# The front of an encoder block in another order: tiles ahead of tables, sums on GpSimd, and attention entered without a border

## The chip, the cores and the metric

The kernel runs on all 8 cores of one Trainium2 chip. Each core works on one batch entry of its own, and the cores exchange nothing. The metric is device time in microseconds (us) of the slowest core. A core has five engines with a queue of instructions each: TensorE (PE), VectorE (DVE), ScalarE (ACT), GpSimd (POOL) and SyncE (SP). They run side by side and wait for each other through semaphores, which the kernel sets and awaits by hand. SP issues transfers to one hardware DMA queue (q1), POOL to one software queue (q0), the one that also converts f32 weights to bf16 on the way.

## The reference

One layer of a bidirectional encoder on `x` (8, 2048, 2048). This case is about its first two parts, the input projection and the start of attention:

```python
h = rms_norm(x, g_mix[layer])
proj = h @ w_in[layer]
c_q, c_kv, k_rope, dq, dk, dv = jnp.split(proj, split_pts, axis=-1)

q = (rms_norm(c_q, g_q_lat[layer]) @ w_uq[layer])      # then nope and rope parts, 8 heads
kv = (rms_norm(c_kv, g_kv_lat[layer]) @ w_ukv[layer])
k_rope = apply_rope(k_rope, cos_r, sin_r)
out_mla = mla_attention(q_nope, q_rope, k_nope, k_rope, v_mla)

dq, dk = apply_rope(dq, cos_d, sin_d), apply_rope(dk, cos_d, sin_d)
lam = exp(sum(lambda_q1 * lambda_k1)) - exp(sum(lambda_q2 * lambda_k2)) + lambda_init
o_diff = diff_attention(dq[..., 0, :], dq[..., 1, :], dk[..., 0, :], dk[..., 1, :], dv, lam)
x = x + jnp.concatenate([out_mla, out_diff], axis=-1) @ w_out[layer]
# then cross attention into 256 memory tokens, a SwiGLU feed-forward, a final RMSNorm
```

## The kernel before

`x` comes transposed, as 16 tiles of 128 x 2048 f32 (1 MB): four blocks of 512 tokens (`tb`), four groups of 512 features (`g`) each; tile `a` is block `a // 4`, group `a % 4`. The program has these stages, each written out engine by engine:

**Front** (`pool_s1`, `sp_s1`, `act_s1`, `dve_s1`, `pe_s1`). For every tile, DVE writes `x * g_mix` as bf16 into `hT` (`x_tile`, L462), ACT squares the tile (`square`, L352 for group 0, L355), and DVE adds the squares into `acc4` (L468), which it folds to 512 wide after group 3 (L471, L474, semaphore `x_fold`). PE multiplies seven chunks of projection weights with each block (L637), 16 matmuls a chunk, and after chunk 3 forms the sums of squares over partitions (L645, `xn_mm`). DVE makes `epsx` of them (L533, `x_eps`), and ACT the root `rrow` (L395, L397, `x_r`), for which the column sums of PE ahead of chunk 5 (L628) wait. The latent norms go the same way (`lat_mean` L517, `lat_root` L383 and L385, `lat_norm` L523). After chunk 0 of the next block PE swaps the halves of the rope key (`kr_swap`, L610); it waits for `lat_mean(1)` and for ACT's copy L410. DVE then multiplies and adds the rope key (L544 to L556). The rope tables `cosd`, `sind`, `cosm`, `sinm` (2048 f32 each) are made by DVE (L478 to L482) and ACT (L359, L360) ahead of and between the first tiles. `xs_t` has two buffers, so SP loads tile `a` when tile `a - 2` has been added.

**Projections.** PE makes 64 tiles of `dq` and `dk` (L141), then 32 tiles of `dv` (L707), with the 112 short tiles of the latent up-projections between them. They need the weights `w_uq`, `w_ukv` (L148, loaded by POOL after the fourth `x_fold`, into the place of `xs_t`) and `w_in` 7 and on, which POOL loads behind those. All results are stored in DRAM by SP (L305, L310, L320, L325).

**Border.** `border` makes every engine drain, signal `stage` and wait for all five.

**Attention** (`pool_s3`, `sp_s3`, `pe_s3`, `act_s3`, `dve_s3`). 12 jobs (4 differential heads, 8 latent heads) in units, each of 4 or 8 groups `g`: scores on PE (L958), exponentials on ACT (L1019), values on PE (L986). The results of a unit lie in one of two halves of PSUM, and unit `u` may overwrite its half only when DVE has read unit `u - 2` (`o_free`). DVE's first instruction in attention multiplies `gsub` (L1095), so it waits for that load. SP's order after the border is: job 0, job 1 (four loads of 512 KB and one of 1 MB each), `memT` (2 MB), `gsub`, `s_kr`. POOL clears pads (L878, L880) and then issues ten loads of `w_st`.

```python
            for u, (ji, kind, h, qi, si) in enumerate(units):
                if u == first_unit(ji) and ji >= 1 and ji + 1 < len(jobs):
                    e.wait_ge(pv_done, G0[u])
                    load(ji + 1)
```

After attention come the output projection, cross attention and the feed-forward; the change leaves their instructions alone but for one reused set of semaphores (`st_p` becomes `st_dv`, with counts from 128).

## Time and profile before

| | before |
|---|---|
| median of 3 runs | 4178.1 us |
| the 3 runs | 4327.6, 3795.8, 4178.1 us |
| the profiled execution, its time | 3797.3 us |
| its span on the slowest core | 3795.6 us |
| spans of the 8 cores | 3775.8 to 3795.6 us |
| PE busy | 3525.1 us (93%) |
| ACT busy | 1041.3 us (27%) |
| DVE busy | 943.6 us (25%) |
| POOL busy | 294.4 us (8%) |

The page is of one execution, on the slowest core, and its times are counted from the start of that core's span. PE busy is not PE at its peak: matmul ends are modelled. Where PE stands still, the views say what ended the wait. A time in one stage is read against the other engines and queues of that stage, and not against the averages of this table.

### The profile page before, as it was taken

Reading aid. Unit: us, or ns where it says so; the run is one execution under the profiler, and the core shown is the slowest. Engines: PE = TensorE matmul, PEld = TensorE weight load, DVE = VectorE, ACT = ScalarE, POOL = GpSimd, SP = SyncE. Lnnn points to the kernel's source line nnn. Section 1 sums busy time; section 2 is a strip of 40 time slices with the busy share of each in tenths; the row PEclk is TensorE's granted clock in tenths of the full one; section 3 lists DMA queues with packets and bytes.
Section 4 is the critical chain, followed back from the end, with each engine's and each line's share of the span. In section 5 each row is a group of like instructions: output and inputs, shape, how many; then the busy total and the mean of one; then the engine's idle time right before and its main releaser. Section 6 shows DMA issues by size and latency. Waiting matters only on the chain.

```text
span 3795.6 us, 50426 instructions; the slowest of 8 cores (3775.8 to 3795.6 us)
## 1 busy us (share of the span) xinstructions
PE 3525.1 (93%) x19090; PEld 1756.8 (46%) x19090; DVE 943.6 (25%) x1886; ACT 1041.3 (27%) x1307; POOL 294.4 (8%) x466
## 2 busy tenths in 40 slices
PE   3799998699999997888789999999999999999997
PEld 1344444577755554333334444444444444444443
DVE  4637510343311112333641001100112111110013
ACT  3332222577777762112430000000001000000001
POOL 0000000000000000000440000000000000000000
PEclk8899998899999998899999999999999999999999
DMA  6353434311122218878654344447655645446643
GB/s 154 92 122 89 90 93 118 87 46 47 35 58 57 64 49 188 191 160 221 181 171 86 70 79 77 71 94 158 133 100 137 126 92 102 90 92 143 124 86 109
DMA packets 164859, 406.24 MB, mean 107 GB/s; under 512 B 62352, under 2 KB 79760, under 8 KB 151568
## 3 DMA queue, kind: packets, MB, share of 16 engines
q0 software_dynamic: 57120, 191.00, 29.9%
q1 hardware_dynamic: 107504, 212.02, 17.3%
q8 instruction: 159, 2.61, 0.3%
q14 instruction: 76, 0.62, 0.1%
HBM read 499.30 MB, written 94.63 MB: 156 GB/s over the span
## 4 chain that ended last, share of the span: by engine, by line
PE 84%; DMA 8%; DVE 3%; issue 2%; ACT 1%; SPq 1%; POOL 0%; DVEq 0%; ACTq 0%; POOLq 0%
PE psA L141 39%; PE psA L1692 8%; PE psB L1692 8%; PE psB L986 6%; PE psB L141 5%; DMA s_x<-arena 5%; PE psB L992 4%; PE psA L967 3%; PE psA L966 3%; PE psA L707 3%; PE psA L958 3%; PE psA L637 1%; DMA arena<-s_mix 1%; PE psB L637 1%; SPq L926 1%
## 5 line engine op out<-in xcount | busy, mean ns | idle before, releaser
L141 PE MATMUL psA<-arena 128*128 128x512 bf16 (+1 forms) x6828 | 1484.2, 378 | 4.9 <-DVE arena L1810 3.4
L141 PEld LDWEIGHTS psA<-arena 128*128 128x128 bf16 x6828 | 668.6, 98 | 806.8 <-issue 10.7
L1019 ACT ACTIVATE arena<-psA 128x1024 bf16<-128x1024 f32 x512 | 523.4, 1023 | 232.9 <-PE psA L958 135.4
L141 PE MATMUL psB<-arena 128*128 128x512 bf16 (+1 forms) x1812 | 429.7, 391 | 60.3 <-DVE arena L1497 21.1
L1733 ACT ACTIVATE arena<-psA 128x512 bf16<-128x512 f32 x176 | 105.1, 597 | 1083.5 <-PE psA L141 1083.5
L820 POOL DMA_DIRECT2D arena<-w_st x328 | 173.5, 535 | 2779.8 <-PE psB L141 1146.5
L1766 DVE TENSOR_TENSOR arena<-psA,arena 128x512 bf16<-128x512 f32 x176 | 121.8, 692 | 1059.8 <-PE psA L141 1053.8
L141 PEld LDWEIGHTS psB<-arena 128*128 128x128 bf16 x1812 | 180.1, 101 | 292.9 <-issue 109.5
L1692 PE MATMUL psA<-arena 128*128 128x512 bf16 x1408 | 312.5, 379 | 2.7 <-DVE arena L1766 2.7
L1692 PE MATMUL psB<-arena 128*128 128x512 bf16 x1408 | 312.5, 379 | 0.0
L986 PE MATMUL psB<-arena 128*128 128x257 bf16 x2048 | 273.1, 276 | 39.7 <-DVEq L1043 27.0
L986 PEld LDWEIGHTS psB<-arena 128*128 128x128 bf16 x2048 | 185.9, 98 | 106.1 <-issue 72.6
L1692 PEld LDWEIGHTS psA<-arena 128*128 128x128 bf16 x1408 | 137.6, 98 | 169.6 <-issue 4.2
L1692 PEld LDWEIGHTS psB<-arena 128*128 128x128 bf16 x1408 | 137.8, 98 | 166.1
L1752 ACT ACTIVATE arena<-arena 128x512 f32<-128x512 f32 x64 | 40.3, 630 | 575.1 <-DVE arena L1810 575.1
L967 PE MATMUL psA<-arena 128*128 128x512 bf16 x512 | 194.0, 379 | 0.0
L966 PE MATMUL psA<-arena 128*128 128x512 bf16 x512 | 194.0, 379 | 0.0
L958 PE MATMUL psA<-arena 128*128 128x256 bf16 x1024 | 156.6, 277 | 12.9 <-DMA arena<-s_qkd 12.9
L992 PEld LDWEIGHTS psB<-arena 128*128 128x128 bf16 x2048 | 119.9, 96 | 100.0 <-issue 99.4
L992 PE MATMUL psB<-arena 128*128 128x129 bf16 x2048 | 157.0, 218 | 1.8 <-ACT arena L1019 1.1
L1810 DVE TENSOR_TENSOR arena<-psA,arena 128x512 f32<-128x512 f32 x32 | 22.0, 687 | 519.0 <-PE psA L1692 519.0
L637 PE MATMUL psA<-arena 128*128 128x512 bf16 x256 | 68.0, 431 | 64.1 <-DVE arena L462 59.3
(160 smaller groups left out, 1964.0 us busy)
## 6 DMA issues: line engine op xcount, KB each, us to landing
arena<-w_st POOLq DMA_DIRECT2D x328, 512.0 KB, 8.8
arena<-s_x SPq DMA_DIRECT2D x40, 1024.0 KB, 12.2
s_x<-arena SPq DMA_DIRECT2D x24, 1024.0 KB, 9.0
arena<-xT SPq DMA_DIRECT2D x16, 1024.0 KB, 4.9
arena<-xT SPq DMA_DIRECT2D x32, 512.0 KB, 6.2
s_x<-arena SPq DMA_DIRECT2D x32, 512.0 KB, 9.3
yT<-arena SPq DMA_DIRECT2D x16, 1024.0 KB, 4.2
arena<-w_in POOLq DMA_DIRECT2D x62, 256.0 KB, 6.4
```

The costliest lines, as they stand in the source:

```text
L141: last = e.matmul(out=out, lhsT=lhs(c), rhs=rhs(c), start=c == 0, stop=c == n - 1)
L637: m = e.matmul(out=bank(ch), lhsT=wcol(ch)[:, c, :], rhs=hT[:, c, tsl], start=c == 0, stop=c == 15)
L707: m = e.matmul(out=bank(i % 3), lhsT=hT[:, c, t * 128:(t + 1) * 128], rhs=wval(w + c // 4)[:, c % 4, :], start=c == 0, stop=c == 15)
L820: e.dma_start(out=ring[q % NR][:, c0:c0 + 2048], in_=w_st[stream[q]][:, c0:c0 + 2048]).then_inc(ld_ring[q % NR], 16)
L958: i = e.matmul(out=psA[:, c0 + j * 256:c0 + (j + 1) * 256], lhsT=k_[:, si, kt * 128:(kt + 1) * 128], rhs=q_[:, si, qi * 256:(qi + 1) * 256 ...
L966: e.matmul(out=b, lhsT=k_[:, 0, ksl], rhs=q_[:, 0, qsl], start=True, stop=False)
L967: i = e.matmul(out=b, lhsT=krz[h % 2][:, ksl], rhs=q_[:, 1, qsl], start=False, stop=True)
L986: i = e.matmul(out=o_bank(u, qc), lhsT=P[:, j * 256 + qc * 128:j * 256 + (qc + 1) * 128], rhs=vb[ji % 2][:, kt, 0:257], start=kt == 0, sto ...
L992: i = e.matmul(out=o_bank(u, qc), lhsT=P[:, j * 512 + qc * 128:j * 512 + (qc + 1) * 128], rhs=vb[ji % 2][:, kt, 128:257], start=kt == 0 an ...
L1019: e.activation(out=PT[g % 3], in_=psA[:, b0 * 512:(b0 + 2) * 512], func=AF.Exp, scale=scale).then_inc(p_done, 1)
L1692: m = e.matmul(out=d_bank(dc, tbp), lhsT=wd_view(blk)[:, f - f0, dc * 128:(dc + 1) * 128], rhs=actT[:, f, tbp * 512:(tbp + 1) * 512], star ...
L1766: e.tensor_tensor(out=actT[:, f, tk * 512:(tk + 1) * 512], in0=bank(2 * (k % 2) + 1), in1=sgb[k % 2], op=ALU.mult).then_inc(act_done, 1)
```

## The change

1. **Order of the front.** The four tiles of block 0 come first on DVE and ACT, then both tables, `cosm`/`sinm` first. The `lambda` loads and their arithmetic move from the start into blocks 1 and 2. `cf` and `pos` are loaded behind tile 2. Where ACT squared tiles `4tb+4` and `4tb+5` ahead of the four latent squares, it now squares them after the second and the fourth of these.
2. **Sums on POOL.** The additions of the squares and the two folds move from DVE to POOL (`x_sums`).
3. **Four tile buffers** for tiles 0 to 11: two new ones lie in the part of `hT` that block 3 fills, so tile 12 waits for the sums of block 2, and tiles 12 to 15 use two buffers.
4. **Arena laid out anew**, so that the rope tables lie where job 0's buffers (`qb[0]`, `kb[0]`, `vb[0]`) are. SP loads job 0 during the `dv` tiles (`load_job0` at i = 66 and i = 86).
5. **No border.** In its place each engine waits for what it overwrites: PE for the last copies, SP for `dv_mm`, `up_mm` and its stores, POOL for `dv_mm`, `up_mm` and the stores.
6. **Four buffers** instead of two for the stored value tiles (`vst`, `s_vst`).

```diff
-        xs_t = [AR.f32(4, 512) for _ in range(2)]
+        xs_t = [AR.f32(2048) for _ in range(2)]
...
+        xs_t = [v.rearrange("p (c t) -> p c t", c=8) for v in xs_t] + [hT[:, 8 * k:8 * k + 8, 1536:2048].bitcast(F32) for k in range(2)]
+        def xs_buf(a):
+            return a % 4 if a < 12 else a % 2
...
+        def x_sums(e, tb):
+            for g in range(1, 4):
+                a = 4 * tb + g
+                e.wait_ge(x_sq, a + 1)
+                if g > 1:
+                    e.wait_ge(x_add, 3 * tb + g - 1)
+                sums = acc4.rearrange("p (c t) -> p c t", c=8)
+                e.tensor_tensor(out=sums, in0=sums, in1=xs(a), op=ALU.add).then_inc(x_add, 1)
+            e.wait_ge(x_add, 3 * tb + 3)
+            e.tensor_tensor(out=acc4[:, 0:1024], in0=acc4[:, 0:1024], in1=acc4[:, 1024:2048], op=ALU.add).then_inc(pool_own, 1)
+            e.wait_ge(pool_own, tb + 1)
+            if tb:
+                e.wait_ge(col_mm, tb)
+            e.tensor_tensor(out=accr, in0=acc4[:, 0:512], in1=acc4[:, 512:1024], op=ALU.add).then_inc(x_fold, 1)
...
+            for tb in range(4):
+                x_sums(e, tb)
             e.wait_ge(x_fold, 4)
             load_w(e, wuq, wview(w_uq, 0, 4, 0, 1536), ld_wl)
...
+                if i == 66:
+                    load_job0(e, "qk")
+                if i == 86:
+                    load_job0(e, "v")
...
+            for a_ in range(4):
+                square(a_)
+            table(0, cosm, sinm)
+            table(1, cosd, sind)
...
-                if tb < 3:
-                    square(4 * tb + 4)
-                    square(4 * tb + 5)
                 for ch in range(4):
                     lat_square(ch)
+                    if tb < 3 and ch in (1, 3):
+                        square(4 * tb + 4 + ch // 2)
...
-                if g:
-                    e.wait_ge(x_sq, a + 1)
-                    e.wait_ge(x_add, 3 * tb + g - 1)
-                    e.tensor_tensor(out=acc4, in0=acc4, in1=xt.rearrange("p c t -> p (c t)"), op=ALU.add).then_inc(x_add, 1)
...
+            for a_ in range(4):
+                x_tile(a_)
+            e.wait_ge(ld_pos, 32)
             step(e.tensor_copy(out=posf, in_=posi))
+            table(1, cosm, sinm)
             table(0, cosd, sind)
-            x_tile(0)
-            x_tile(1)
-            table(1, cosm, sinm)
-            x_tile(2)
-            x_tile(3)
...
-            load(0)
+            e.wait_ge(dv_mm, 32)
+            e.wait_ge(up_mm, UP_V)
             load(1)
             e.dma_start(out=memf, in_=memT).then_inc(ld_mem, 16)
             e.dma_start(out=gsub, in_=gsub_d.partition_broadcast(128)).then_inc(ld_gsub, 16)
...
-            e.wait_ge(pads, 4)
+            e.wait_ge(dv_cp, 32)
+            e.wait_ge(up_cp, cp_n(UP_V - 1))
+            e.wait_ge(qk_done, 64)
+            e.wait_ge(up_rd, 16)
             scores(0)
...
             def _(e):
                 pe_s1(e)
-                border(e)
                 pe_s3(e)
```

Three places in the order of the instructions. The first is DVE at the start of the front: before, from the cast of the positions to the first sum. L496 is the cast, L478 to L482 one table, L462 a tile's multiplications, L468 a sum.

```order
L496 CAST arena<-arena 128x2048 [waits ld_pos]
L478 TENSOR_SCALAR arena<-arena,cf_sb 128x2048 [waits dve_own]
L479 TENSOR_SCALAR arena<-arena 128x2048 [waits dve_own]
L480 TENSOR_SCALAR arena<-arena 128x2048 [waits dve_own]
L481 TENSOR_TENSOR arena<-arena 128x2048 [waits dve_own]
L482 SCALAR_TENSOR_TENSOR arena<-arena 128x2048 [waits dve_own]
L462 TENSOR_SCALAR arena<-arena,cols_sb 128x512 [waits ld_xs0]
L462 TENSOR_SCALAR arena<-arena,cols_sb 128x512 x3
L462 TENSOR_SCALAR arena<-arena,cols_sb 128x512 [waits ld_xs1]
L462 TENSOR_SCALAR arena<-arena,cols_sb 128x512 x3
L468 TENSOR_TENSOR arena<-arena 128x2048 [waits x_sq,x_add]
```

The same place now, from the second tile on (L498 is a tile's multiplications, L519 the cast, L504 to L508 the first table):

```order
L498 TENSOR_SCALAR arena<-arena,cols_sb 128x512 [waits ld_xs1]
L498 TENSOR_SCALAR arena<-arena,cols_sb 128x512 x3
L498 TENSOR_SCALAR arena<-arena,cols_sb 128x512 [waits ld_xs2]
L498 TENSOR_SCALAR arena<-arena,cols_sb 128x512 x3
L498 TENSOR_SCALAR arena<-arena,cols_sb 128x512 [waits ld_xs3]
L498 TENSOR_SCALAR arena<-arena,cols_sb 128x512 x3
L519 CAST arena<-arena 128x2048 [waits ld_pos]
L504 TENSOR_SCALAR arena<-arena,cf_sb 128x2048 [waits dve_own]
L505 TENSOR_SCALAR arena<-arena 128x2048 [waits dve_own]
L506 TENSOR_SCALAR arena<-arena 128x2048 [waits dve_own]
L507 TENSOR_TENSOR arena<-arena 128x2048 [waits dve_own]
L508 SCALAR_TENSOR_TENSOR arena<-arena 128x2048 [waits dve_own]
```

All four tiles now stand ahead of the cast and of both tables, and no sum stands on DVE. The second place is POOL between the first weights and those of the up-projections, before:

```order
L270 DMA arena<-w_in 128x1024 x8
L274 DMA cb_sb<-cb 128x512
L270 DMA arena<-w_in 128x1024 x6
L148 DMA arena<-w_uq 128x2x1536 [waits x_fold]
L148 DMA arena<-w_uq 128x2x1536
```

and now, at the last of the four blocks' sums (L275 an addition, L277 and L281 the folds):

```order
L275 TENSOR_TENSOR arena<-arena 128x2048 [waits x_sq]
L275 TENSOR_TENSOR arena<-arena 128x2048 [waits x_sq,x_add] x2
L277 TENSOR_TENSOR arena<-arena 128x1024 [waits x_add]
L281 TENSOR_TENSOR arena<-arena 128x512 [waits pool_own,col_mm]
L148 DMA arena<-w_uq 128x2x1536 [waits x_fold]
L148 DMA arena<-w_uq 128x2x1536
L148 DMA arena<-w_ukv 128x2x2048
```

POOL's weight loads stand behind its own sums. The third place is SP from the last stores of the projections on (L310 and L325 store values; L914 to L916 load a job; L927 loads `gsub`), before:

```order
L325 DMA s_vm<-arena 128x4x128 [waits up_cp]
L914 DMA arena<-s_qkd 128x2048 [waits st_kr,st_qk0,st_dv0,st_up0,st_vm0,st_qk1,st_dv1,st_up1,st_vm1,stage]
L915 DMA arena<-s_qkd 128x2048
L914 DMA arena<-s_qkd 128x2048
L915 DMA arena<-s_qkd 128x2048
L916 DMA arena<-s_vd 128x16x256
L914 DMA arena<-s_qkd 128x2048
L915 DMA arena<-s_qkd 128x2048
L914 DMA arena<-s_qkd 128x2048
L915 DMA arena<-s_qkd 128x2048
L916 DMA arena<-s_vd 128x16x256
L926 DMA arena<-memT 128x4096
```

and now (L958 to L960 load a job, L971 `memT`, L972 `gsub`):

```order
L358 DMA s_vm<-arena 128x4x128 [waits up_cp]
L958 DMA arena<-s_qkd 128x2048 [waits st_kr,st_qk0,st_up0,st_qk1,st_up1,st_dv0,st_vm0,st_dv1,st_vm1,st_dv2,st_vm2,st_dv3,st_vm3,dv_mm,up_mm]
L959 DMA arena<-s_qkd 128x2048
L958 DMA arena<-s_qkd 128x2048
L959 DMA arena<-s_qkd 128x2048
L960 DMA arena<-s_vd 128x16x256
L971 DMA arena<-memT 128x4096
L972 DMA arena<-gsub 128x256
```

One job is gone from in front of `memT` and `gsub`; the other job and `memT` still stand there.

## Rows read from the trace of the kernel before

**Rows 1.** Busy time in two stretches: PE, PEld, DVE, ACT, POOL; clock, DMA share, GB/s

```profile
0.00:208.00 208.00, 124.69 (x517) 54.13 (x518) 114.24 (x157) 72.01 (x83) 17.88 (x36) 0.89 0.54 125
632.00:692.00 60.00, 15.86 (x106) 11.47 (x107) 1.75 (x8) 10.77 (x12) 9.22 (x14) 0.64 0.96 232
```

**Rows 2.** Waits, 560 to 700 us: engine and releaser, us in total, times, longest

```profile
DVE arena L1095 <- DMA arena<-gsub: 182.8, 1, 182.8
...
PE psB L986 <- DVEq L1043: 27.0, 1, 27.0
...
PE psA L958 <- DMA arena<-s_qkd: 12.9, 1, 12.9
```

**Rows 3.** Timeline across the border: start, length in us, engine, what; wait before it

```profile
634.93 0.33 SPq L914 DMA_DIRECT2D arena<-s_qkd  x1
...
636.87 0.72 SPq L916 DMA_DIRECT2D arena<-s_vd  x1
...
639.75 5.29 POOL L820 DMA_DIRECT2D arena<-w_st  x10 [0.54 <-POOL arena L880]
...
646.46 0.58 SPq L916 DMA_DIRECT2D arena<-s_vd  x1
...
650.98 1.88 PE L986 MATMUL psB<-arena 128*128 128x257 bf16 x8 [4.44 <-DMA arena<-s_vd]
...
689.60 0.29 DVE L1095 TENSOR_SCALAR arena<-arena 128x256 f32<-128x256 f32 x1 [182.79 <-DMA arena<-gsub]
...
691.64 1.88 PE L986 MATMUL psB<-arena 128*128 128x257 bf16 x8 [27.03 <-DVEq L1043]
```

**Rows 4.** DMA issues, 634.9 to 637.5 us (job 0): KB each, median us to landing

```profile
arena<-s_vd SPq DMA_DIRECT2D x1, 1024.0 KB, 13.9
```

**Rows 5.** DMA issues, 637.6 to 671 us (job 1 and behind)

```profile
arena<-s_vd SPq DMA_DIRECT2D x1, 1024.0 KB, 29.4
```

**Rows 6.** Timeline, start of the front: DVE, ACT and PE up to the first root

```profile
24.36 1.23 DVE L496 CAST arena<-arena 128x2048 f32<-128x2048 int32 x1 [3.01 <-DMA arena<-pos]
...
34.38 1.67 DVE L462 TENSOR_SCALAR arena<-arena,cols_sb 128x512 bf16<-128x512 f32 x4
...
36.33 1.68 DVE L462 TENSOR_SCALAR arena<-arena,cols_sb 128x512 bf16<-128x512 f32 x4 [0.28 <-DMA arena<-xT]
...
54.45 1.91 ACT L359 ACTIVATE arena<-arena 128x2048 f32<-128x2048 f32 x1 [11.21 <-DVE arena L482]
...
78.33 2.04 ACT L377 ACTIVATE arena<-psA 128x512 bf16<-128x512 f32 x4
...
81.57 1.28 ACT L395 ACT_TABLE_LOAD   x1 [1.20 <-DVE arena L533]
...
84.42 1.02 PE L628 MATMUL psB<-ones_f,arena 128*128 128x1 f32 x8 [1.98 <-ACT arena L397]
```

**Rows 7.** Waits of PE, 100 to 208 us

```profile
PE psB L610 <- DVE arena L517: 15.7, 3, 5.4
```

**Rows 8.** Timeline, last handover between blocks and start of the projections

```profile
171.93 1.91 ACT L355 ACTIVATE arena<-arena 128x2048 f32<-128x2048 f32 x1 [4.50 <-DVE arena L462]
...
179.06 1.42 POOL L148 DMA_DIRECT2D arena<-w_uq  x2 [169.44 <-DVE arena L474]
...
179.25 0.58 PE L610 MATMUL psB<-arena,cb_sb 128*128 128x512 bf16 x1 [5.13 <-DVE arena L517]
...
207.64 3.61 PE L141 MATMUL psA<-arena 128*128 128x512 bf16 x16 [1.53 <-DVE arena L523]
```

**Rows 9.** DMA issues, 181.1 to 182.5 us (`w_in` 7)

```profile
arena<-w_in POOLq DMA_DIRECT2D x2, 256.0 KB, 21.8
```

**Rows 10.** All additions of POOL at L894: ns min/median/max, first and last start

```profile
L894 POOL TENSOR_TENSOR arena<-arena x60: 1258/1270/1543, 1799.1 to 1944.4; 128x512 f32<-128x512 f32 x60
```

**Rows 11.** All of DVE's L1562 (two operands in SBUF), the same columns

```profile
L1562 DVE SCALAR_TENSOR_TENSOR arena<-arena,cols_sb x64: 739/745/2047, 1841.2 to 2037.8; 128x512 bf16<-128x512 f32 x64
```

More of the change, by code:

```diff
@@ L193, in build_program @@
         rrow = [AR.f32(512) for _ in range(2)]
+        AR.off = mark
+        stg = [AR.bf(S) for _ in range(2)]
+        o_cq = AR.off
+        cq = AR.bf(4, S)
+        AR.off = o_cq
+        posi = AR.f32(S).bitcast(I32)
+        posf = AR.f32(S)
+        wring = [AR.bf(2048) for _ in range(NW)]
+        mark = AR.off
         epsx = AR.f32(512)
@@ L225, in build_program @@
         dv_mm, dv_cp = sem("dv_mm"), sem("dv_cp")
-        st_dv = [sem("st_dv0"), sem("st_dv1")]
+        st_dv = [sem(f"st_dv{k}") for k in range(4)]
         ld_wl = sem("ld_wl")
@@ L229, in build_program @@
         st_up = [sem("st_up0"), sem("st_up1")]
-        st_vm = [sem("st_vm0"), sem("st_vm1")]
+        st_vm = [sem(f"st_vm{k}") for k in range(4)]
         NWB = 31
@@ L559, in dve_s1 @@
             e.wait_ge(lat_n, 8)
+            e.wait_ge(lam_exp, 2)
+            step(e.tensor_tensor(out=sm[:, 7:8], in0=sm[:, 6:7], in1=sm[:, 5:6], op=ALU.subtract))
+            own.done(e.tensor_scalar(out=sm[:, NEGLAM:NEGLAM + 1], in0=sm[:, 7:8], scalar1=-0.2, scalar2=None, op0=ALU.add))
             def turn(i):
@@ L825, in build_program @@
         VW = 260
-        qb = [AR.bf(2, S) for _ in range(2)]
-        kb = [AR.bf(2, S) for _ in range(2)]
-        vb = [AR.bf(16, VW) for _ in range(2)]
+        assert AR.off >= o_tab
+        qb, kb, vb = [], [], []
+        for k in range(2):
+            qb.append(AR.bf(2, S))
+            kb.append(AR.bf(2, S))
+            vb.append(AR.bf(16, VW))
+            assert k or AR.off <= end_tab
         krz = [AR.bf(S) for _ in range(2)]
@@ L1571, in build_program @@
         ld_p = [sem(f"ld_p{k}") for k in range(4)]
-        st_p = [sem(f"st_p{k}") for k in range(4)]
+        st_p, st_p0 = st_dv, 128
         ld_x3 = [sem("ld_x3_0"), sem("ld_x3_1")]
```

213 lines of the change are left out of this document (111 added, 102 removed).

## The prediction

> **What bounds the kernel now.** I read the page first (PE is busy 93% of the span), then the busy time by stretches, to find where PE is not. Two stretches touch the change. In the first 208 us PE works 124.7 us, so 83 are open; in the 60 us from 632 to 692 it works 15.9, so 44 are open [rows 1]. Between them the projections keep PE full, and the change adds nothing there that PE waits for.
>
> The waits of 560 to 700 us, read next, split the 44: 12.9 us for job 0's queries and keys, 27.0 for `o_free`, that is for DVE, and 4.4 for job 0's values between them [rows 2, 3]. DVE itself waits for the landing of `gsub`. So there are two stalls in a row, and only the first is the border's. The timeline shows it: projections end near 632, loads start at 634.93, values start at 650.98, two units run, then PE stands until 691.64, 2.0 us after DVE's first instruction at 689.60 [rows 3]. `gsub` stands behind 8 MB on SP's queue (two jobs of 3, `memT` of 2), and POOL's ten `w_st` loads, issued at 639.75, share the DMA engines (busy share 0.96) [rows 1, 3].
>
> In the front I followed three waits. (1) PE's first root: DVE makes cast and one table in 10.0 us (24.36 to 34.38) before it touches a tile, then the second table (8.7, the same less the cast), and PE gets `x_r` at 84.42 [rows 6]. (2) At each handover between blocks `kr_swap` waits about 5.2 us for `lat_mean(1)`, which stands behind the sum and both folds on DVE: 15.7 us in three [rows 7]. (3) At the end, POOL issues `w_uq` at 179.06, just after the fourth fold, and `w_in` 7, issued behind it at 181.1 to 182.5, lands 21.8 us later, at about 203.6; PE wants it at 207.64 [rows 8, 9]. That slack is 4.0 us, a transfer hidden today by little.
>
> **The change part by part.**
>
> *Tiles ahead of tables.* The fourth tile must land first. On SP's queue positions landed by 24.36 and tile 1 at 36.3, with tile 0 between them: 6 us per MB while both queues load [rows 6]. Five MB (tiles 0 to 3, positions) at that pace from about 2 us give 32; I bound it by 27 and 38. Then DVE: tile 1.7, cast 1.2, two tables 17.4, so angles ready at 52.3. POOL now adds beside it. Its 512-wide addition takes 1.27 us [rows 10], so 2048 wide is estimated at four times that, 5.1, with folds of 2.5 and 1.3: 9.0 us for the last addition and both folds. Do these hold up DVE? L1562, with both operands in SBUF, takes 0.745 us and at worst 2.047, longer by 1.30, one whole POOL addition; POOL's own worst is longer by 0.27 [rows 10, 11]. So one waits for the other's full length. I charge DVE all 9.0: 61.3. No row shows the tile multiplications beside POOL; 0 and 9 bound this.
>
> The Trainium skill says the same as a rule (page "SBUF — State Buffer", section "Who interferes with whom"): VectorE and GpSimd lock a shared port pair for a whole instruction, also against VectorE's two-port modes. By it the 9.0 stands; without it x_r would come 9 us sooner. The skill's GPSIMD Engine Reference ("3.1 Elementwise") gives 4.5 us for the 2048-wide f32 addition; by that price each block's last fold would come about 0.6 to 1 us sooner.
>
> Behind the angles ACT has two sines of 1.9, four latent squares 2.0, two tile squares of 1.9, and from table load to root 2.9 (81.57 to 84.42): 12.5, so `x_r` comes at 73.8 against 84.42 [rows 6, 8]. Gain 10.6, taken as 11. (DVE's two tiles and `epsx`, 4.1 us, lie beside ACT's 9.7.) `lambda` moves to blocks 1 and 2, under 2 us on engines that are waiting: nothing.
>
> *Sums to POOL, handovers.* `lat_mean(1)` no longer stands behind sums. Next late is ACT's copy, behind the last tile square: square 171.93 to 173.84, copy about 0.6 (a latent square takes 0.5 [rows 6]), so the swap starts at 174.5, not 179.25 [rows 8]: 4.75 gained per handover. Two count fully: 9.5. Against it, at the next root: POOL's addition and folds end 9.2 us behind the swap, DVE then still has one rope-key operation and `epsx` (0.7 each, as L1562 in rows 11) and two tiles (1.7 each [rows 6]), 14.0 in all. PE is there in 11 (48 matmuls, at 3.6 for 16 [rows 8]) and has 3.6 of chunk 4 as cover, but ACT's square of the second tile (1.9) and the root (1.5) come between: about 2.7 lost, in blocks 1 and 2: 5.4 back. Bounds 0 and 9. The folds themselves are on time (9.2 against 11).
>
> *The last handover.* In the same coordinates the fourth fold ends at 174.5 + 9.2 = 183.7 instead of 178.6, because POOL takes 9.0 us behind the last square where DVE takes 4.7. `w_in` 7 lands 25.0 after the fold (203.6 less 178.6), so at 208.7. PE would be ready at 207.64 - 4.75 = 202.9. So the third gain turns into a wait for weights of about 6 us, and the projections start 1.1 later than today in that frame. Front in all: -11 - 9.5 + 5.4 + 1.1 = **-14**. Bounds: 27 gained (tile early, no lock, addition short), 5 lost.
>
> *New buffers for tiles, and tile 12's wait for block 2's sums:* tiles 1 to 11 load a tile or two earlier; tile 15 waits for POOL's addition of tile 13 and still lands about when DVE asks. Nothing either way.
>
> *Job 0 loaded during the `dv` tiles.* Five issues on SP, about 0.4 us each (the first is 0.33 [rows 3]), and 3 MB, in a stretch where stores have four buffers now. Nothing on PE.
>
> *No border.* Attention starts when the last copies are done, about 632.8 instead of waiting 12.9 + 4.4 [rows 2, 3]; two units (13.6 us, from 650.98 to 691.64 - 27.03) then take PE to 646 or 648, where it waits for `gsub` as before. So those 17 us are worth nothing by themselves. What counts is how much sooner `gsub` lands. SP's queue still starts near 634.9, after the last stores, but with 3 MB less ahead. Before, job 0's values landed at 636.87 + 13.9 = 650.8 and job 1's at 646.46 + 29.4 = 675.9, so job 1 cost 25.1 us of shared queue; `gsub` landed just before 689.60 [rows 3, 4, 5]. Taking job 1 out of 689.5 gives 664.4. Job 0 was ahead of POOL's loads of 639.75; POOL now starts about 4 us sooner (its memsets, from 634.93 on before, run during the last stores), so job 1 shares a little: +2. `gsub` at 666.5, 23.0 sooner. Bounds: 15 (all of job 1 at the shared pace, as before) and 29 (job 1 as fast as job 0, and `memT` ahead of part of `w_st`). Taken: **-23**, since the new head of the queue stands where job 0 stood.
>
> *Sum.* The profiled execution took 3797.3, its span 3795.6. 3797.3 - 14 - 23 = **3760 us**. The median of the three runs shown is 4178, far above; the lowest of them, 3795.8, is the profiled one's equal. The sum belongs to that level, and so does the predicted time.
>
> **The rivals.**
>
> *Front in full* (0.15): the lock costs nothing and additions are shorter. Then -27 in front: 3797 - 27 - 23 = 3747. For it: DVE has gaps in each block. Against it: the 2.047 of rows 11.
>
> *Second stall gone* (0.10): `gsub` lands before the two units end, because SP's queue runs nearly alone. Then attention gains all 44 of rows 1: 3797 - 14 - 44 = 3739. For it: job 0's pace (3 MB from 634.93 to 650.8). Against it: 5 MB at even that pace end at 661, not 646.
>
> *Front moves to POOL* (0.15): the addition costs about 8 rather than 5.1 us. Each microsecond more is 1.75 per block with the folds, so five later per block; after slack of 2 that is 3 in three blocks and 5 at the last fold, so the front gains nothing: 3774 to 3785. For it: operands now in 256-element pieces, DVE in between.
>
> *Slower than before* (0.05): the same mechanism decides the sign where it eats 37 us, at about 8 us per microsecond of addition: from about 10 us an addition. At 12 it gives 3797 - 37 + 8 x 7 = 3816. Against it: four short additions cannot cost more than 5.1 unless the port is lost to DVE each time.
>
> The move of job 0's load does what it says under all of these; that it brings nothing by itself is part of the forecast (0.55).
>
> **How the numbers follow.** Forecast 3760. The range, 3735 to 3788, leaves out the slower case, and the joint case of the first two rivals (3726). A change under 2% (76 us) is about what a measurement of this kernel cannot tell from none. Over 2% faster needs under 3721: everything at once, 0.05. Over 2% slower needs over 3873: 0.03. Within: 0.92.
>
> **What would show it.** Right: PE's first attention matmul 1 to 2 us after its last projection; then one stall of about 20 us ended by DVE, whose L1095-like instruction waits for `gsub`, landing about 32 us after SP's first load of job 1; handovers without a wait for `lat_mean`; PE's first projection waiting for `w_in` or `w_ukv`; DVE tile or table operations stretched by POOL. Wrong: no stall after the two units (second rival); POOL additions away from 5.1; `x_fold` as PE's releaser (third); a fourth tile well off 32 us; a new wait in the `dv` tiles.

## The result and the profile after

| | before | changed |
|---|---|---|
| median of 20 runs each, on one chip | 3953.0 us | 3792.1 us |
| lowest of them | 3789.1 us | 3783.4 us |
| ratio, with its 95% interval | | 0.9969 (0.9959 to 0.9980) |
| span of the profiled execution | 3795.6 us | 3788.9 us |
| spans of the 8 cores | 3775.8 to 3795.6 us | 3770.5 to 3788.9 us |
| DVE / POOL busy | 943.6 / 294.4 us | 929.1 / 366.3 us |

In some executions the cores of one die run at a lower granted clock and the time is some per cent longer, which lifts the median of before; the ratio and all means below leave such executions and cores out. 0.3% of 3797 is 12 us, about a third of the 37 that I forecast, and 3792 us lies 4 above the range given (3735 to 3788).

How the 12 us come about is told by stretches. The means over the cores are of the moments named:

| moment, mean over 8 cores | before | changed | difference |
|---|---|---|---|
| ScalarE's copy behind the first projection | 207.9 us | 216.3 us | +8.4 |
| last copy of a value | 628.4 | 636.6 | +8.2 |
| DVE's first use of `gsub` | 686.6 | 676.7 | -9.9 |
| end of the last exponential of the attention | 1407.5 | 1397.3 | -10.2 |

So the front lost 8 us where I had it gain 14, and the border half gave 18 (58.3 us from last copy to `gsub` before, 40.1 after) where I had it give 23. The DVE timeline of the changed kernel shows the front's loss (columns as in [rows 6]; `L498` is the tile multiplication, `L519` the cast of the positions):

```profile
9.02 1.67 DVE L498 TENSOR_SCALAR arena<-arena,cols_sb 128x512 bf16<-128x512 f32 x4 [7.43 <-DMA arena<-xT]
15.94 1.67 DVE L498 TENSOR_SCALAR arena<-arena,cols_sb 128x512 bf16<-128x512 f32 x4 [5.25 <-DMA arena<-xT]
30.49 1.67 DVE L498 TENSOR_SCALAR arena<-arena,cols_sb 128x512 bf16<-128x512 f32 x4 [12.88 <-DMA arena<-xT]
50.99 1.67 DVE L498 TENSOR_SCALAR arena<-arena,cols_sb 128x512 bf16<-128x512 f32 x4 [18.83 <-DMA arena<-xT]
52.58 1.22 DVE L519 CAST arena<-arena 128x2048 f32<-128x2048 int32 x1
...
54.88 4.68 POOL L275 TENSOR_TENSOR arena<-arena 128x2048 f32<-128x2048 f32 x1 [16.01 <-ACT arena L389]
55.30 5.34 DVE L505 TENSOR_SCALAR arena<-arena 128x2048 f32<-128x2048 f32 x1
59.70 3.14 POOL L277 TENSOR_TENSOR arena<-arena 128x1024 f32<-128x1024 f32 x1
...
70.91 1.23 DVE L505 TENSOR_SCALAR arena<-arena 128x2048 f32<-128x2048 f32 x1
...
90.57 1.84 PE L653 MATMUL psB<-ones_f,arena 128*128 128x1 f32 x8 [20.45 <-ACT arena L425]
```

The first two tiles come 7 us apart, the third 14.5 us behind the second, and the fourth, with the positions between, at 51 instead of my 32. Behind it `L505` takes 5.34 us beside an addition of POOL and 1.23 without one: the lock that I charged. The first root lets PE's `L653` start at 90.57, against 84.42 in [rows 6]; in the mean over the cores it is 91.2 against 81.9, 9.3 us later.

At the handovers the wait for DVE of [rows 7] is gone, and the swaps stand 34.4 and 34.2 us apart where they had stood some 36.6 apart. At the last one the new wait is longer than forecast, and the group behind it takes 6.13 us against the 3.61 of [rows 8]. Its granted clock, from 211.4 to 217.5 us, is 0.58 in the mean, mostly the lower of the two levels (1.2 GHz), behind a standstill of 10.20 us; in the kernel before it was 1.00, behind one of 1.53 us:

```profile
142.97 0.38 PE L636 MATMUL psB<-arena,cb_sb 128*128 128x512 bf16 x1 [0.46 <-ACT arena L442]
...
177.15 0.38 PE L636 MATMUL psB<-arena,cb_sb 128*128 128x512 bf16 x1 [0.46 <-ACT arena L442]
...
184.11 1.47 POOL L281 TENSOR_TENSOR arena<-arena 128x512 f32<-128x512 f32 x1 [0.20 <-POOL arena L277]
...
211.41 6.13 PE L141 MATMUL psA<-arena 128*128 128x512 bf16 x16 [10.20 <-DMA arena<-w_in]
```

At the border two of the three rows of [rows 2] are gone and the third is as long as before; the rest is as forecast there (PE's first scores 1.4 us behind the last copy, SP's first load of job 1 at 642.20):

```profile
DVE arena L1162 <- DMA arena<-gsub: 166.6, 1, 166.6
...
PE psB L1049 <- DVEq L1110: 28.3, 1, 28.3
```

```profile
640.38 1.03 PE L1019 MATMUL psA<-arena 128*128 128x256 bf16 x8 [1.36 <-ACT arena L482]
...
642.20 0.33 SPq L958 DMA_DIRECT2D arena<-s_qkd  x1
...
643.16 5.30 POOL L847 DMA_DIRECT2D arena<-w_st  x10
...
645.45 14.19 SPq L971 DMA_DIRECT2D arena<-memT  x1
```

### The profile page after: what moved, and what is told of

It reads as the page before. It is cut to its first block, busy times and chain, and to the rows that moved or that the text cites. A ratio compares the mean times of both kernels' runs of the same rounds, so it can differ in the third digit from the quotient of the medians.

```text
span 3788.9 us, 50440 instructions; the slowest of 8 cores (3770.5 to 3788.9 us)
## 1 busy us (share of the span) xinstructions
PE 3514.6 (93%) x19090; PEld 1753.5 (46%) x19090; DVE 929.1 (25%) x1866; ACT 1040.9 (27%) x1306; POOL 366.3 (10%) x486
## 4 chain that ended last, share of the span: by engine, by line
PE 82%; DMA 9%; DVE 3%; issue 2%; ACT 1%; SPq 1%; POOL 1%; DVEq 0%; ACTq 0%; POOLq 0%
PE psA L141 39%; PE psA L1760 8%; PE psB L1760 8%; PE psB L1049 6%; PE psB L141 5%; DMA s_x<-arena 5%; PE psB L1055 4%; PE psA L734 3%; PE psA L1028 3%; PE psA L1027 3%; PE psA L1019 3%; DMA arena<-xT 2%; DMA arena<-s_mix 1%; DMA arena<-w_in 1%; POOL arena L938 1%
## 5 line engine op out<-in xcount | busy, mean ns | idle before, releaser
L141 PE MATMUL psA<-arena 128*128 128x512 bf16 (+1 forms) x6828 | 1487.3, 379 | 13.6 <-DMA arena<-w_in 10.2
L141 PEld LDWEIGHTS psA<-arena 128*128 128x128 bf16 x6828 | 669.4, 98 | 817.8 <-issue 23.2
L1760 PE MATMUL psA<-arena 128*128 128x512 bf16 x1408 | 312.5, 379 | 2.7 <-DVE arena L1834 2.7
L1049 PE MATMUL psB<-arena 128*128 128x257 bf16 x2048 | 270.5, 274 | 37.4 <-DVEq L1110 28.3
L1820 ACT ACTIVATE arena<-arena 128x512 f32<-128x512 f32 x64 | 40.4, 631 | 575.0 <-DVE arena L1878 575.0
L1028 PE MATMUL psA<-arena 128*128 128x512 bf16 x512 | 194.0, 379 | 0.0
L1027 PE MATMUL psA<-arena 128*128 128x512 bf16 x512 | 194.0, 379 | 0.0
L734 PE MATMUL psA<-arena 128*128 128x512 bf16 x512 | 117.9, 384 | 4.3 <-DMA arena<-w_in 4.3
```

The costliest lines, as they stand in the source:

```text
L141: last = e.matmul(out=out, lhsT=lhs(c), rhs=rhs(c), start=c == 0, stop=c == n - 1)
L734: m = e.matmul(out=bank(i % 3), lhsT=hT[:, c, t * 128:(t + 1) * 128], rhs=wval(w + c // 4)[:, c % 4, :], start=c == 0, stop=c == 15)
L1027: e.matmul(out=b, lhsT=k_[:, 0, ksl], rhs=q_[:, 0, qsl], start=True, stop=False)
L1028: i = e.matmul(out=b, lhsT=krz[h % 2][:, ksl], rhs=q_[:, 1, qsl], start=False, stop=True)
L1049: i = e.matmul(out=o_bank(u, qc), lhsT=P[:, j * 256 + qc * 128:j * 256 + (qc + 1) * 128], rhs=vb[ji % 2][:, kt, 0:257], start=kt == 0, sto ...
L1760: m = e.matmul(out=d_bank(dc, tbp), lhsT=wd_view(blk)[:, f - f0, dc * 128:(dc + 1) * 128], rhs=actT[:, f, tbp * 512:(tbp + 1) * 512], star ...
```

## The experiments

All are edits of the changed kernel, timed beside the kernel before. The moments are means over four to eight cores of the profiled execution.

| run | ratio to before (95% interval) | first projection | last copy to `gsub` | end of attention |
|---|---|---|---|---|
| before | 1 | 207.9 us | 58.3 us | 1407.5 us |
| changed kernel | 0.9969 (0.9959, 0.9980) | 216.3 | 40.1 | 1397.3 |
| third and fourth tile in plain rows | 0.9941 (0.9917, 0.9965) | 197.0 | 39.5 | 1378.1 |
| plain rows, and positions behind the tiles | 0.9953 (0.9921, 0.9985) | 195.6 | 39.5 | 1376.2 |
| plain rows alone, sums on VectorE | 0.9920 (0.9884, 0.9957) | 199.8 | 39.1 | 1380.7 |
| positions behind the tiles alone | 0.9998 (0.9969, 1.0026) | 213.5 | 40.2 | 1395.1 |
| `w_in` 7 early | 0.9934 (0.9911, 0.9958) | 207.1 | 40.4 | 1390.7 |
| border half alone | 0.9965 (0.9951, 0.9979) | 208.7 | 38.5 | 1387.2 |
| border put back | 0.9991 (0.9969, 1.0013) | 214.9 | 35.3 | 1390.6 |
| job 0's load put back | 1.0031 (1.0005, 1.0057) | 217.0 | 65.3 | 1423.9 |
| `w_st` held for `gsub` | 0.9950 (0.9916, 0.9984) | 215.6 | 24.4 | 1381.6 |
| `gsub` first | 0.9918 (0.9893, 0.9943) | 216.1 | 9.1 | 1374.1 |
| plain rows, `gsub` first, `w_in` 7 early | 0.9820 (0.9779, 0.9861) | 187.1 | 9.3 | 1348.1 |
| that, and `w_in` 3 to 6 held | 0.9873 (0.9856, 0.9890) | 196.4 | 9.1 | 1356.4 |

The ratios tell the large effects; for edits of under 10 us the intervals overlap, and only the moments of the traces can tell them. Five rows run the same front (changed kernel, border put back, job 0's load put back, `w_st` held, `gsub` first), and their first projections lie between 214.9 and 217.0 us: a difference of 2 us in that column can be scatter.

**1. Where the fourth tile's delay comes from.** The new buffers 2 and 3 are the last 512 columns of `hT`, so a partition's row of 8 KB falls into eight pieces. The first run gives the block's third and fourth tile plain rows:

```
-        xs_t = [... for v in xs_t] + [hT[:, 8 * k:8 * k + 8, 1536:2048].bitcast(F32) for k in range(2)]
+        xs_first = [arena_t[:, o:o + 4096].bitcast(F32).rearrange("p (c t) -> p c t", c=8) for o in (end0, end0 + 4096)]
+        xs_t = [... for v in xs_t] + xs_first + [hT[:, 8 * k:8 * k + 8, 1536:2048].bitcast(F32) for k in range(2)]
```

> The changed kernel, but the third and fourth tile of x (the first block's) are loaded into plain 8 KB rows of the arena (where ckv and the row roots will lie) instead of the last 512 columns of hT, where one partition's row falls into eight pieces of 1 KB. Nothing else moves. Theory A (the pieces make the fourth tile late: it landed at 50.9 us where the forecast had 32, each of these two taking 14.5 and 12.5 us): the queue's packets fall by about 1,800, the third tile lands near 23 us and the fourth near 38, tables and sums follow 12 us sooner, end of the front about 10 us sooner, 3782 us against the changed kernel's 3792. Theory B (what holds the front back is the port that VectorE and GpSimd share, x sums beside the tables): the landing moves, but the first root of x's row follows by less than 4 us, 3789 to 3792.

DVE's timeline in this version, core 5, and the hardware queue's row of the page (packets, MB, share of 16 engines) in the changed kernel and in this one:

```profile
8.23 1.68 DVE L501 TENSOR_SCALAR arena<-arena,cols_sb 128x512 bf16<-128x512 f32 x4 [6.64 <-DMA arena<-xT]
14.76 1.68 DVE L501 TENSOR_SCALAR arena<-arena,cols_sb 128x512 bf16<-128x512 f32 x4 [4.85 <-DMA arena<-xT]
22.14 2.41 DVE L501 TENSOR_SCALAR arena<-arena,cols_sb 128x512 bf16<-128x512 f32 x4 [5.71 <-DMA arena<-xT]
33.09 1.67 DVE L501 TENSOR_SCALAR arena<-arena,cols_sb 128x512 bf16<-128x512 f32 x4 [8.54 <-DMA arena<-xT]
...
72.65 1.84 PE L656 MATMUL psB<-ones_f,arena 128*128 128x1 f32 x8 [19.40 <-ACT arena L428]
```

```profile
q1 hardware_dynamic: 112880, 212.02, 17.4%
```

```profile
q1 hardware_dynamic: 111088, 212.02, 17.2%
```

The kernel before moved the same bytes on this queue in 107,504 packets. The changed kernel has 5,376 more, 896 for each of six tiles in pieces (128 rows, eight pieces for one); 1,792, two tiles' worth, are gone here. The fourth tile now lands at 33.0 (32 was forecast), the root moves from 90.57 to 72.65, the first projection by 19.3 us. Theory A; the gain was larger than its 10 to 12, as I had counted with 38 for the tile. Against before the front is then 10.9 us sooner, near my -14.

The positions on the queue behind the tiles, with and without the plain rows, are the cross-check:

```
-                if a == 2:
+                if a == 3:
                     e.dma_start(out=cf[:], in_=cf_d).then_inc(ld_pos, 16)
```

> The changed kernel with cf and the positions loaded behind the fourth tile instead of ahead of it. Theory A (each of the two tiles in pieces costs the queue 12 to 14 us wherever it stands): the fourth tile lands near 43 instead of 50.9, the positions behind it near 51, the cast waits for them, and the tables end where they ended, the first long group within 2 us of the changed kernel's, 3790 to 3793. Rival B (the slot of the positions is what made the fourth tile late): the tables end 6 to 8 us sooner, 3785.

> Third and fourth tile in plain rows, and cf and the positions behind the fourth tile. With both in plain rows the fourth tile would land near 24 and the positions near 30, so VectorE has its four tiles done by 27 and waits 3 us for the positions: tables end 2 to 3 us sooner than with the plain rows alone, first long group 194 to 197 us. Theory of a mere rate (bytes ahead decide): these numbers. Rival: no change, since the cast then waits for the positions as long as the fourth tile had waited.

DVE's timeline, first with the pieces (core 4), then with plain rows (core 7):

```profile
30.51 1.67 DVE L498 TENSOR_SCALAR arena<-arena,cols_sb 128x512 bf16<-128x512 f32 x4 [13.12 <-DMA arena<-xT]
47.45 1.68 DVE L498 TENSOR_SCALAR arena<-arena,cols_sb 128x512 bf16<-128x512 f32 x4 [15.26 <-DMA arena<-xT]
49.97 1.23 DVE L519 CAST arena<-arena 128x2048 f32<-128x2048 int32 x1 [0.85 <-DMA arena<-pos]
```

```profile
19.25 7.50 DVE L501 TENSOR_SCALAR arena<-arena,cols_sb 128x512 bf16<-128x512 f32 x8 [2.00 <-DMA arena<-xT]
30.88 2.08 DVE L522 CAST arena<-arena 128x2048 f32<-128x2048 int32 x1 [4.14 <-DMA arena<-pos]
```

With pieces, and nothing between them, the two tiles still take 14.8 us (behind the second, at 15.72) and 16.9; the positions behind come 2.5 us after the last. So the positions' slot is not the main cause: without it the tile came only 3.5 us sooner. This pair is also the fairest price of the pieces, as nothing but the rows differs: from landing to landing, in the mean over eight cores, the two tiles take 15.4 and 16.2 us in pieces and 3.8 and 4.6 in plain rows. With plain rows both tiles are done with the multiplications by 26.8, but the cast waits for the positions, and what is left (the tables end 0.7 us sooner, 2 to 3 expected) is taken by POOL's additions, which now fall on the multiplications (7.50 us for two tiles, 3.3 when alone) and the cast (2.08 for 1.22).

Why do pieces cost so much: each by itself, or only beside the loads of `w_in`? Three runs hold `w_in` on POOL until the fourth tile has landed (`e.wait_ge(ld_xs[3], 16)` ahead of the rest of the loads): in pieces from `w_in` 3 on, in pieces from `w_in` 1 on, and in plain rows from `w_in` 1 on.

> The changed kernel (third and fourth tile in pieces of 1 KB), with GpSimd holding w_in 3 to 6 until the fourth tile has landed. Theory A (a piece costs the queue by itself, whatever loads beside it; as in the plain version, where this hold moved the fourth tile by about 1 us): third tile near 30 us, fourth at 47 to 51. Theory B (the pieces lose because the two queues take turns packet by packet, and SP's packets are then an eighth of the size; without packets of w_in beside them they run as fast as plain ones): the tiles come 6 to 8 us apart once w_in 0 to 2 are through, the fourth at 35 to 42.

> The same with only w_in 0 and cb ahead of the hold, so that SP's queue runs nearly alone from about 10 us on. Theory A: third tile at 28 or later, fourth at 45 or later. Theory B: third tile near 20, fourth near 27 to 30. TensorE gets its weights late either way, so the time of the whole says nothing of the two.

> The version with third and fourth tile in plain rows, with only w_in 0 and cb ahead of the hold: the reference for the run before. If rows of 8 KB run at SP's own pace once alone, 3 to 4 us per MB, the fourth tile lands near 22 to 24 instead of 31 to 33 us. If theory B holds, the version in pieces comes within 4 us of it; if A, 18 us or more behind it.

DVE's timeline, third and fourth tile, on core 5 of each in this order (the second tile's multiplications start at 16.41, 15.66 and 15.91):

```profile
28.86 1.67 DVE L501 TENSOR_SCALAR arena<-arena,cols_sb 128x512 bf16<-128x512 f32 x4 [10.78 <-DMA arena<-xT]
35.51 1.67 DVE L501 TENSOR_SCALAR arena<-arena,cols_sb 128x512 bf16<-128x512 f32 x4 [4.98 <-DMA arena<-xT]
```

```profile
20.48 1.67 DVE L500 TENSOR_SCALAR arena<-arena,cols_sb 128x512 bf16<-128x512 f32 x4 [3.14 <-DMA arena<-xT]
29.46 1.67 DVE L500 TENSOR_SCALAR arena<-arena,cols_sb 128x512 bf16<-128x512 f32 x4 [7.31 <-DMA arena<-xT]
```

```profile
20.73 1.67 DVE L503 TENSOR_SCALAR arena<-arena,cols_sb 128x512 bf16<-128x512 f32 x4 [3.15 <-DMA arena<-xT]
28.30 1.68 DVE L503 TENSOR_SCALAR arena<-arena,cols_sb 128x512 bf16<-128x512 f32 x4 [5.89 <-DMA arena<-xT]
```

Theory B. With `w_in` 1 to 6 out of the way the third tile in pieces comes 4.8 us behind the second, like the plain one, and the fourth, with the positions between, 1.2 us behind the plain one (in the mean 5.2 us for 3.9, and 0.8). In the first run the third tile, beside `w_in` 0 to 2, still takes 12.5 us, and positions and fourth tile together 6.6 once those are through. A piece by itself costs little; beside the casting loads it costs the queue its share of the engines.

The packets of the two queues show how. First the changed kernel from 17 to 30 us (core 5), then the run with plain rows and the positions behind, from 16 to 26 us (core 7); q0 is POOL's queue, q1 SP's, with packets, MB and share of the engines:

```profile
q0 software_dynamic: 935, 1.65, 81.0%
q1 hardware_dynamic: 930, 0.87, 27.3%
```

```profile
q1 hardware_dynamic: 431, 2.09, 61.3%
q0 software_dynamic: 434, 0.66, 44.1%
```

While both queues have work they move equal numbers of packets, whatever these hold; on the eight cores of the changed kernel the two counts differ by 5 at most, of 751 to 935. So SP's queue gets the smaller part of the bytes when its packets are pieces, and the larger part when they are plain rows. The Trainium skill's page "DMA: Bandwidth & Descriptors", section "Queues, rings and completion order", says that each DMA engine takes turns between the queues that have work for it, a packet at a time; by that a queue whose packets hold an eighth of the bytes gets the smaller part, and the equal counts agree with it. Of the time of the whole the three runs with a hold (one to three executions each) say nothing: with the weights held, the first root comes at 77.6 us in plain rows where it came at 70.7 without a hold (means).

**2. The shared port.** The sums back on VectorE, on top of plain rows (`x_sums` gone from POOL, the addition and the folds again in `x_tile`, and ScalarE's squares in the order of before):

> The version with the third and fourth tile in plain rows (whose front ran its first long group 19.5 us sooner than the changed kernel's), with the sums of x put back on VectorE and ScalarE's order in the blocks as before. Theory A (GpSimd's sums beside the tables and the roots cost VectorE what the forecast said, 9.0 us at the tables and 5.4 at the roots, but save VectorE 8 to 9 us of work in each of the three next blocks): tables end some 5 us sooner, VectorE's additions add 2.1 us a tile, the period of the blocks goes from 34.5 to 36 to 38 us and the first long group comes 0 to 3 us later than with the sums on GpSimd, but w_in 7 comes sooner, so within 3 us of it in all. Rival B (the shared port is the larger loss): the first long group comes 5 us or more sooner than with the sums on GpSimd.

The first projection came at 199.8 us instead of 197.0. Theory A in the sum, though not in the parts: the tables end no sooner (VectorE does its own addition and folds, 4.2 us and a wait of 2.2 for the square ahead of them, where it had lost 7 to the lock), and the swaps are 37.1 and 36.7 us apart on core 1, against 34.4 and 34.2, with `lat_mean` back as their releaser:

```profile
PE psB L649 <- DVE arena L544: 15.4, 3, 5.1
```

So for the front moving the sums is worth 2.8 us, little more than scatter: the four cores behind each mean lie between 193.1 and 199.4 us and between 198.0 and 201.8, and the ratios (0.9941 and 0.9920) do not confirm a gain. What the runs do show is that the lock did not cost more than the move saved; a loss of 5 us or more, rival B, did not come.

How dear the lock gets is shown best by a run meant for something else, `w_in` 3 to 6 held on POOL until the fourth tile has landed (on top of the version of the last table row but one):

```
-            for w in range(1, 7):
-                load(w)
+            load(1)
+            load(2)
+            e.wait_ge(ld_xs[3], 16)
+            for w in range(3, 7):
+                load(w)
```

> The version with three edits (tiles in plain rows, gsub first, w_in 7 early: 3740 us), and GpSimd holding w_in 3 to 6 until the fourth tile of x has landed. Theory A (the casting w_in loads share the engines with the x tiles at the start): the fourth tile lands near 22 instead of 30, tables and every swap 6 to 8 us sooner, first long group at 180, 3732 us. Rival B: w_in 4 to 6, now later, hold TensorE's first block by as much, or GpSimd's late sums do; within 3 us of 3740 or slower.

Timeline of its core 5, DVE and POOL:

```profile
29.82 1.67 DVE L506 TENSOR_SCALAR arena<-arena,cols_sb 128x512 bf16<-128x512 f32 x4 [8.96 <-DMA arena<-xT]
30.25 8.14 POOL L299 DMA_DIRECT2D arena<-w_in  x8 [24.85 <-DMA arena<-xT]
...
36.79 8.29 DVE L515 TENSOR_TENSOR arena<-arena 128x2048 f32<-128x2048 f32 x1
38.38 17.58 POOL L278 TENSOR_TENSOR arena<-arena 128x2048 f32<-128x2048 f32 x3
62.63 2.29 DVE L515 TENSOR_TENSOR arena<-arena 128x2048 f32<-128x2048 f32 x1
65.03 2.29 DVE L516 SCALAR_TENSOR_TENSOR arena<-arena 128x2048 f32<-128x2048 f32 x1
```

Theory A fell. The tile lands at 29.7 on this core, in the mean only 0.2 us sooner than without the hold (30.5 for 30.7), far from the 22 expected, and the front is 9 us later. POOL's eight issues (8.14 us) push all three additions and the folds onto the tables. One subtraction takes 8.29 us where it takes 2.29 alone, and cast to second table end 35.9 us (31.41 to 67.3), where the work alone is 18.6: 17.3 us lost beside 22.8 of POOL's. Rival B, by its second reason.

**3. The last handover.** POOL issues `w_in` 7 between the last addition and the folds, and PE waits for `w_uq` and `w_ukv` at the first short tile:

```
+            if tb == 3:
+                load(7)
             e.wait_ge(x_add, 3 * tb + 3)
```

> The changed kernel, with GpSimd issuing w_in 7 between the last addition and the two folds of the fourth block, ahead of w_uq and w_ukv instead of behind them, and TensorE waiting for w_uq and w_ukv at the first short tile. Theory A (the 10.2 us that TensorE waits for w_in 7 and the cold group behind it are lost): w_in 7 lands by 195, the first long group starts at 201, the first short tile waits up to 4 us for w_ukv, the values end 8 to 11 us sooner, 3782. Rival B: w_uq and w_ukv, now behind, hold the first short tile as long as w_in 7 held the long one; within 3 us of the changed kernel.

Timeline of its core 5:

```profile
181.96 1.11 POOL L296 DMA_DIRECT2D arena<-w_in  x2
...
185.65 1.47 POOL L283 TENSOR_TENSOR arena<-arena 128x512 f32<-128x512 f32 x1 [0.21 <-POOL arena L279]
...
203.62 3.61 PE L141 MATMUL psA<-arena 128*128 128x512 bf16 x16 [1.53 <-DVE arena L539]
...
209.95 1.87 PE L141 MATMUL psA<-arena 128*128 128x512 bf16 x4 [2.51 <-DMA arena<-w_ukv]
```

Theory A: the wait for weights is gone, the group runs at 3.61 us, and PE waits 2.5 us at the first short tile instead. Mean over the cores, the first copy is 9.2 us sooner and the last value's copy 7.2.

**4. The border half, taken apart.** First that half alone, with the front in the order of before:

> The border half of the change alone: job 0 loaded during the values, no border, the new arena, four buffers for the values' stores, but the front in the order of before (tables first, two buffers for x, sums of x on VectorE). Theory A (the new front loses 8.4 us up to the first long group, and the border half gives 18): 3784 to 3786 us, that is 18 us under before and 6 to 9 under the changed kernel, its first long group at 208 us as before. Rival B (the new front's loss is covered later, the gsub wait being bound to SP's queue): same as the changed kernel within 2 us, 3792.

It has its first projection at 208.7, as before, `gsub` 38.5 us behind the last copy, and ends the attention 20.3 us under before and 10.1 under the changed kernel. By its trace this is theory A: as built, the new front was a loss. The two timed ratios (0.9965 and 0.9969) do not tell these versions apart. Then, from the changed kernel, the border put back alone, and job 0's load put back alone (its five issues just ahead of `load(1)`):

> The changed kernel with the border put back between the values and the attention (all five engines drain and wait for each other), job 0 still loaded during the values. Theory A (the border itself costs nothing, since the scores stop for gsub behind it in any case and SP gets to its loads no sooner without it): same within 3 us, 3792 to 3795. Rival B: SP's five loads, memT's and gsub's wait for the values' stores again, the stop ends 8 to 12 us later, 3800 to 3804.

> The changed kernel, no border, but job 0's five loads are issued behind the values again, ahead of job 1's. Theory A (what the border half gave is only that 5 loads less stand ahead of gsub in SP's queue, the scores wait for gsub): the first scores wait for job 0 some 10 us, gsub lands 16 to 20 us later, 698 instead of 680, and the kernel ends 16 to 20 us later, 3808 to 3812. Rival B (the gain is mostly the border's and the values' stores'): gsub lands less than 8 us later, 3800 or less.

Waits between 600 and 712 us with job 0's load put back (core 6):

```profile
PE psB L1047 <- DVEq L1108: 26.6, 1, 26.6
PE psA L1017 <- DMA arena<-s_qkd: 20.7, 1, 20.7
```

From the last copy to `gsub` it is 65.3 us without border and without the early load, 40.1 with the early load. So the early load is worth 25.2 (16 to 20 expected); without it this version is slower than the kernel before (1.0031). Taking away the border costs 4.8 us (40.1 against 35.3). The kernel before gives a second figure, 7.0 (65.3 against 58.3), but it has another front and another arena too, which count as well: the border half alone has 38.5 where the changed kernel has 40.1. The border was no stop: it was about 5 us of help. The time of the run with the border back (0.9991) is not resolved from the changed kernel's, and its trace ends the attention 6.7 us sooner, 1.4 of them there by the first projection, where the code is the same; the rival's loss of 8 to 12 us is in neither its `gsub` nor its attention. What the border does is to keep POOL's casting `w_st` loads behind SP's: on core 5 of both they start 4.2 us after SP's first load with it (643.87 and 639.62) and 1.0 us after without (643.16 and 642.20). The same delay, taken further, was tried by itself:

```
+            e.wait_ge(ld_gsub, 16)
             pool_stream(e, 0, 22 + NR)
```

> The changed kernel, with GpSimd holding the whole w_st stream until gsub has landed. Theory A (gsub's landing, 37 us behind SP's first issue, is the queue's pace while the casting w_st loads move half of the bytes beside it; without the border they start with SP's own and take 3 to 7 us from it): gsub lands 14 to 20 us sooner, 660 to 665, and the attention ends that much sooner; w_st is not wanted before its first use in the memory's keys, where a new wait may give some back; 3772 to 3780. Rival B (gsub waits in SP's queue only, whatever GpSimd moves): gsub at 676 to 680, 3792.

> The changed kernel with one line moved: SP loads gsub ahead of job 1's five loads instead of behind them and memT. Theory A (the 28 us stop of the scores after the values is the wait for gsub and nothing else): gsub lands near 650 instead of 680, the stop of 28.3 us shrinks below 3 us, and the kernel ends some 25 us sooner, 3767 us. Rival B: another load takes its place, job 1's, memT's or the w_st stream's next in the same queues, and over half of the 25 us comes back before the attention ends: 3780 or more.

Waits of 600 to 712 us, first with `w_st` held (core 5), then with `gsub` first (core 7):

```profile
DVE arena L1163 <- DMA arena<-gsub: 150.2, 1, 150.2
...
POOL arena L847 <- DMA arena<-gsub: 20.2, 1, 20.2
...
PE psB L1050 <- DVEq L1111: 11.6, 1, 11.6
```

```profile
DVE arena L1162 <- DMA arena<-gsub: 134.3, 1, 134.3
...
PE psB L1049 <- DVEq L1110: 4.6, 1, 4.6
```

With `w_st` held, `gsub` comes 15.7 us sooner against the last copy, the stop shrinks from 28.3 to 11.6, and the attention ends 15.7 us sooner. With its load ahead of job 1's it comes 31.0 sooner, the stop shrinks to 4.6 (under 3 expected), and the attention ends 23.2 sooner: no other load took its place, so rival B fell.

**5. The three edits together.**

> Three edits together: third and fourth tile in plain rows, gsub's load ahead of job 1's, w_in 7 ahead of the folds. If they add up: 17 to 19 us (the tiles), 25 to 28 (gsub), 8 to 11 (w_in 7) under the changed kernel, 3736 to 3742 us, ratio to before 0.983 to 0.985. Rival: with the scores no longer stopped, job 1's or memT's load is late and gives 10 us back, 3750.

They add up: 3740.2 us in the median of six runs, the ratio 0.982 (0.978 to 0.986), by the ratios 1.5% under the changed kernel; the attention ends 49.2 us sooner, where the three edits by themselves gave 19.2, 23.2 and 6.6. The interval has 0.98 in it, so whether this version is 2% faster than the kernel before is not settled. The first projection starts on time, at 187.1 in the mean, and `gsub` is there 9.3 us behind the last copy. This version is faster than both kernels.

## Why the prediction missed

**The step that failed** is the first: "Five MB (tiles 0 to 3, positions) at that pace from about 2 us give 32; I bound it by 27 and 38." The pace of 6 us per MB was read from plain rows beside `w_in`, and it holds for plain rows beside `w_in` only; tiles 2 and 3 went into pieces, and beside `w_in` they took 14 to 17 us each, as the two queues took turns by the packet. The tile landed at 50.9, 19 us late, beyond the bound. The diff showed the pieces (`hT[:, 8 * k:8 * k + 8, 1536:2048]`), and I had listed them under the third rival, as a price for the addition, not for the load. With plain rows the tile lands at 33.0. Nearly all of the front's miss is this one term. In the mean the first root came 9.3 us later where I had it 11 sooner, and everything behind it gained 0.9 where I had 3: 20 of the 22 us stand at the root. The changed kernel with plain rows, whose front is 19 us shorter, is inside my range.

**Term by term.** *Lock at the tables*: 9.0 charged; 25.6 us from cast to second table's end (52.58 to 78.2) against 18.6 alone, so 7.0. *Angles to root*: 12.5 forecast, 12.4 measured (78.2 to 90.57). *First root*: forecast 11 sooner; it came 6 later on the two cores shown and 9.3 in the mean, as core 0 of before (84.42), from which I worked, is 2.5 behind its mean; in plain rows it is 11.2 sooner in the mean (70.7). *POOL's addition*: 5.1 estimated, 4.5 measured (it ran at 4.49 to 4.68 us). The 4.5 of the Trainium skill's GPSIMD Engine Reference ("3.1 Elementwise"), which I had set beside my estimate, agrees with these rows. Four 512-wide instructions of 1.27 make 5.08 us, 0.58 more than one of 2048; so by an estimate from these two widths 0.19 us of each instruction does not grow with the width, and I had counted it four times for once. *Handovers*: net 1.9 and 2.7 us in the means (swaps 36.3 and 36.9 us apart before, 34.5 and 34.2 now), 2 forecast (4.75 less 2.7); ahead of the first swap, where nothing was to be set against the 4.75, 2.9 came (17.6 us from the root for 20.5). *Last handover*: the fold's end 8.4 us behind the swap for 9.2, `w_in` 7 25.6 behind the fold for 25.0, both right; but PE stood still from 24.1 us behind the swap, where I had it ready at 28.4, so the wait was 10.2 for 6 (1.5 of it would have been a wait for DVE, as the run with `w_in` 7 early shows; the rest of that difference was not looked into), and the slow group behind it, 2.5 us, was in no term.

*Border*: -23 forecast, -18.1 measured, inside the bounds of 15 and 29. Its two parts, 25.1 for a job's place in the queue and +2 for sharing with POOL's loads, measure 25.2 and +7.0 when the border goes first, 23.0 and +4.8 when the load moves first; either way the sharing was sized too small. *Second stall stays, and is the longer one*: right, at 28.3 us where I had about 20. *Job 0's load during the values*: no new wait of PE there, as forecast.

*Sum*: front +8.4 instead of -14, border -18 instead of -23: -10 instead of -37, and the runs say -12.

**The rivals.** "Front moves to POOL" came nearest in time (3774 to 3785), but not by its mechanism: additions were shorter than forecast, not longer. "Front in full" and "second stall gone" did not come; the second would have needed SP's queue to run nearly alone, and even with `w_st` held `gsub` came 24 us behind the last copy. That the time would stay within 2% was right at 0.92; that such a change can't be told from none was not, as the interval of 0.9969 ends at 0.9980.

## What to carry to other kernels

A transfer's pace belongs to its row length and to what runs beside it: when a buffer moves into a strided place, count the packets, and where another queue is busy allow for it: here a megabyte in pieces took two to four times the plain one. A small load that an engine waits for belongs ahead of the large ones of its queue, before any barrier or load is moved around it: one line (`gsub`) ended the attention 23.2 us sooner, the whole change 10.2. And a barrier whose wait is read as its cost may be holding back another engine's transfers: price its removal with what starts earlier by it.
